# A limit of three gathers in flight while GpSimd issues gathers 3 to 10 of an expert lookup

## The edit

Before gathers 3 to 10 (numbered from 0) GpSimd also waits until the gather three places earlier has landed. Gathers 0 to 2 and those from 11 on are issued under the same conditions as before. Nothing else differs.

```diff
 ROWS, NEW_ROWS = len(ROW_KB), 11
 DIAGS = 4
+IN_FLIGHT = 3
...
                 if j == NEW_ROWS:
                     used_wait(eng, S, len(CHUNKS) - 1)
+                if IN_FLIGHT <= j < NEW_ROWS:
+                    eng.wait_ge(row_in[j - IN_FLIGHT], 16)
                 if j >= ROWS:
                     eng.wait_ge(S["added"], j - ROWS + 1)
```

## The computation

```python
def block(xt):                                        # 128 tokens
    q = (xt @ wq).reshape(128, PEER_HEADS, 2, PEER_HALF)          # 8 heads
    s = jnp.einsum('thpd,hpnd->thpn', q, subkeys)                 # 2 x 128 key scores a head
    v_top, i_top = lax.top_k(s, K)                                # K = 16
    ...
    best, pos = lax.top_k(cand..., K)
    experts = ...                                                 # 16 of 16,384 a head and token
    g = jax.nn.softmax(best, axis=-1)
    h = jnp.einsum('td,thkd->thk', xt, u[experts])
    act = jax.nn.gelu(h, approximate=False) * g
    return jnp.einsum('thk,thkd->td', act, v[experts])
```

## The kernel as it stood

| | |
|---|---|
| time, median of 3 runs | 624.79 us (624.51 to 625.39) |
| profiled execution: its own time / span of its slowest core | 628.5 us / 626.7 us |
| spans of the 8 cores | 621.5 to 626.7 us |
| TensorE (PE) busy | 502.9 us (80%) |
| VectorE (DVE) busy | 349.7 us (56%) |
| GpSimd (POOL) busy | 122.6 us (20%) |
| gathers (queue q0) | 134.23 MB, 64.0% of 16 DMA engines over the span |
| all DMA | 182.69 MB, mean 292 GB/s |
| chain that ended last | PE 45%, DMA 40%, DVE 8%, issue 4% |
| gather issue on GpSimd, mean | 949 ns, x127 |

### One profiled run, no edit

The page is one execution under the profiler, slowest core; times in us unless marked ns, Lnnn a source line. Parts: engine busy times, 40 slices in busy tenths (PEclk is TensorE's granted clock), DMA queues, the critical chain, the costliest instruction groups (busy, mean ns, idle before and its releaser), DMA issues.

```text
span 626.7 us, 5243 instructions; the slowest of 8 cores (621.5 to 626.7 us)
## 1 busy us (share of the span) xinstructions
PE 502.9 (80%) x1730; PEld 298.1 (48%) x1730; DVE 349.7 (56%) x834; ACT 195.9 (31%) x391; POOL 122.6 (20%) x133
## 2 busy tenths in 40 slices
PE   4999999999999886986785777768776777487694
PEld 3887878778748776432332333223322333233241
DVE  5915442679754747965655646645655563433443
ACT  4497633357723223231211221131131121111123
POOL 0000000000000511452233222322332223224200
PEclk9999999999999968998789787887878778979799
DMA  8999640349998699999999999999999999999993
GB/s 235 327 286 297 190 144 25 134 123 316 331 332 307 183 320 317 294 339 333 337 336 334 337 338 334 335 334 333 334 335 334 334 334 339 335 332 341 336 340 116
DMA packets 28683, 182.69 MB, mean 292 GB/s; under 512 B 3568, under 2 KB 4080, under 8 KB 8048
## 3 DMA queue, kind: packets, MB, share of 16 engines
q0 software_dynamic: 18576, 134.23, 64.0%
q1 hardware_dynamic: 10080, 48.12, 23.7%
HBM read 181.81 MB, written 0.52 MB: 291 GB/s over the span
## 4 chain that ended last, share of the span: by engine, by line
PE 45%; DMA 40%; DVE 8%; issue 4%; ACT 2%; POOL 0%; SPq 0%; DVEq 0%; POOLq 0%; ACTq 0%
DMA expert_rows<-experts,expert 39%; PE banks L737 14%; PE banks L196 7%; PE banks L197 6%; PE banks L198 6%; PE banks L489 5%; DVE expert_rows L1214 3%; PE banks L657 2%; DVE w_lo L938 1%; PE banks L470 1%; PE banks L625 1%; PE banks L606 1%; DMA w_raw<-first_weights 1%; DVE scores_diff L1080 1%; ACT diag L913 1%
## 5 line engine op out<-in xcount | busy, mean ns | idle before, releaser
L737 PE MATMUL banks<-expert_rows,diag 128*128 128x512 f32 x512 | 277.1, 704 | 99.0 <-ACT diag L913 99.0
L1214 DVE CUSTOM_DVE_ANT_0 expert_rows<-expert_rows,banks 128x1024 f32<-128x1024 f32 x128 | 155.4, 1220 | 159.1 <-DMA expert_rows<-experts,expert 158.8
L737 PEld LDWEIGHTS banks<-expert_rows,diag 128*128 128x128 f32 x512 | 112.8, 226 | 262.6 <-issue 137.8
L453 POOL DMA_INDIRECT expert_rows<-experts,expert x127 | 120.5, 949 | 469.4 <-PE banks L737 234.3
L907 ACT ACTIVATE act<-hidden,rstd_sb 128x4 f32<-128x4 f32 (+2 forms) x39 | 11.6, 296 | 227.2 <-DVE hidden L1214 227.2
L913 ACT ACTIVATE diag<-ident_sb,act_w 128x128 f32<-128x128 f32 x128 | 42.1, 391 | 73.4 <-DVE act_w L1219 70.4
L938 DVE TENSOR_TENSOR w_lo<-w_raw,w_hi 128x2048 fp32r<-128x2048 f32 (+2 forms) x23 | 48.4, 2104 | 25.4 <-ACT w_hi L747 25.2
L196 PE MATMUL banks<-w_hi,xT 128*128 128x512 f32 (+1 forms) x128 | 50.8, 397 | 8.5 <-DVE xT L938 8.5
L197 PE MATMUL banks<-w_lo,xT 128*128 128x512 f32 (+1 forms) x128 | 49.2, 385 | 0.0
L198 PE MATMUL banks<-w_hi,xT 128*128 128x512 f32 (+1 forms) x128 | 49.2, 384 | 0.0
L747 ACT ACTIVATE w_hi<-w_raw 128x2048 fp32r<-128x2048 f32 (+2 forms) x23 | 40.4, 1759 | 8.1 <-DMA w_raw<-first_weights 4.3
(11 more groups left out here) (192 smaller groups left out, 421.5 us busy)
## 6 DMA issues: line engine op xcount, KB each, us to landing
w_raw<-weights SPq DMA_DIRECT2D x32, 1024.0 KB, 10.1
x_raw<-x_rows SPq DMA_DIRECT2D x8, 512.0 KB, 15.0
x_gained<-x_near SPq DMA_DIRECT2D x8, 256.0 KB, 9.3
x_gained<-x_far SPq DMA_DIRECT2D x4, 512.0 KB, 14.1
expert_rows<-experts,expert POOLq DMA_INDIRECT x127, 27.0
gate_bias_sb<-gate_bias SPq DMA_DIRECT2D x1, 1024.0 KB, 4.9
subkeysT<-subkeys SPq DMA_DIRECT2D x1, 1024.0 KB, 11.9
w_raw<-first_weights SPq DMA_DIRECT2D x2, 256.0 KB, 5.1
```

The costliest lines, as they stand in the source:

```text
L453: eng.indirect_dma_start(rows[j % ROWS][:, :], None, experts, bass.IndirectOffsetOnAxis(expert[:, j:j + 1], 0)).then_inc(row_in[j % ROWS], 16)
L737: last = nc.tensor.matmul(bank[:, 2 + b, :], diag[j % DIAGS][:, :], rows[j % ROWS][:, D + b * 512:D + (b + 1) * 512], start=False, stop=j ...
L1214: nc.vector.tensor_tensor_reduce(out=u, in0=u, in1=x_ps, scale=1.0, scalar=0.0, op0=ALU.mult, op1=ALU.add, accum_out=hidden[:, j:j + 1]).t ...
```

## Forecast, written ahead of the run

The gather stream was taken to bound the kernel (DMA share 0.99, 335 GB/s); 1.7 to 2.8 us of DMA time back, less about 0.7 us, made 1.5 us: 623.3 us, between 619.5 and 626.5 us.

## Measured

Run time stayed within half a per cent, down by 0.29%.

Over 20 runs of each kernel the changed one takes 623.67 us (median) against 625.35 us before; the ratio is 0.9971, 95% interval 0.9961 to 0.9982, so it is faster by 0.29%. The executions that left the traces lie further apart than the medians, 628.5 us before and 622.19 us after (spans 626.7 and 620.4 us), so the difference of the two traces is not all due to the change; runs in which one die was disturbed are left out of the ratio.

A forecast was written before the change was run, and what follows sets the result against it.

The forecast's parts named there:

- The path from TensorE's lost time to the gather stream: TensorE's late work frees gathers 11 to 13 at 243.45 us, gather 14 at 253.99 us; DMA then drops to 264 GB/s.
- two wrong terms of the sum: 1.1 us lost at 216 to 220 us, counted as gain, and about 0.7 us for the added waits, counted as cost.
- about 6 us of TensorE's stall go: In the middle of one head's query product, about 6 us of stall go; 1.7 to 2.8 us of DMA time return.
- The hole alone: Slow DMA at 264 GB/s behind gather 14's late issue: 0.85 us lost, and as much again allowed around it.
- The further 1.1 us: DMA time lost at 216 to 220 us, where the rate is 244 GB/s, counted as part of what comes back.
- TensorE's own term: Stall that TensorE loses in the trickling query product and the change removes: about 6 us.
- the wait before eight gathers: Gathers 3 to 10 come one per 3.3 us against 3.13 us saturated: at most 1.4 us lost, part absorbed.
- TensorE's trickle: Single matmuls in one head's query product, gaps of 1.20 and 1.81 us, taken for instructions late through the flooded DMA.
- The strongest way to the other side: Landing stays near 11 us, one gather per 4 us, 7 us lost, some 3 absorbed: 628.5 us; slower by over 0.2%: 0.22.

The follow-up runs named there:

- second trace of the changed kernel: The changed kernel run again without further change, on a third chip: 631.9 us, ratio 0.9991 to the kernel before on that chip.
- second run of the kernel before: The kernel before, unchanged, run again on the third chip: 633.9 us, ratio 0.9987.

## Afterwards

### Why the prediction held, and which steps did not

The forecast was 623.3 us, 1.5 us faster than before; measured were 623.67 us, 1.7 us below the median of the kernel before in the same set of runs (625.35 us). The path from TensorE's lost time to the gather stream was right; that the size came out so close is partly luck, as two wrong terms of the sum offset each other (below).

Main cause of the measured outcome: while GpSimd issues eleven gathers in an unbroken row, TensorE loses some 6 to 10 us on the four cores of a die; that delays gathers 11 to 14, and the gather stream, which sets the end, runs at 280 to 328 GB/s instead of 336 to 341 between 250 and 264 us. On the stalled cores gather 11 left at 240.85 to 243.45 us, on the others of the same execution at 233.18 to 235.20 us. With the limit none of 16 cores in two traces stalled, without it 8 of 16 did; counted by die, as the stall comes by die, that is none of four against two of four. Over all eight traces, four with the limit and four with gathers in an unbroken row of eight or eleven, one die stalls in each of the latter and none in the former.

When TensorE was made to wait by a semaphore, until gather 3 had landed, the gain was gone: the ratio to the kernel before was 1.0035 (1.0008 to 1.0063) with the limit kept, and 1.004 (1.0021 to 1.0059) with only one of its eight waits left. On the chip of the latter the changed kernel itself stood at 0.9991 (0.9969 to 1.0014). So this wait, on all eight cores, costs 1.004 / 0.9991, some 0.5%, whether the other gathers are held back or not. That is more than the stall is seen to cost: on these chips some cores had a lower clock (0.81 at 200 to 212 us), and there the wait adds some 3 us to the kernel before, which in its trace on such a chip did not stall on them. On cores at full clock at 200 to 212 us the changed kernel was 0.9 us (0.3 to 1.5) shorter than the kernel before and the one with the wait put back 0.8 us longer; on the others the change gave nothing (629.3 us both times). On the first chip no core had the lower clock in the runs of the changed kernel that enter the ratio, which fits the clearer gain there. That the stall is the part the change gives back is shown in sign and place; that it is all of the 0.29% is not, since the stall differs between executions.

Step: about 6 us of TensorE's stall go, and only some 1.7 to 2.8 us of DMA time come back. Right in kind. With a wait of TensorE of 1 to 4 us, up to the landing of gather 2, the ratio stayed at 0.9979 (0.9961 to 0.9997) and the rate at 330 GB/s or more: gathers already in flight cover a delay of some 6 us of gather 14, and only what goes beyond it reaches the end. The hole alone was worth 2.0 us on the slowest core of the profiled run before, where the forecast had put 1.7 us. The further 1.1 us, which it saw lost at 216 to 220 us (244 GB/s) and which make the 1.7 to 2.8, can't be put down to the stall: core 5, which did not stall, moved 254 GB/s there, and a core of the second trace of the changed kernel 240 GB/s. TensorE's own term was too small: its last query product released gather 11 at 243.45 us, and the same work ended about 10 us earlier after the change, not 6. The stall put the next head back by 7.8 us (225.36 for 217.60 us), and that head then took 5.76 us instead of 3.74 us, as it ran at a granted clock of 0.5, the lower of the two levels, until about 229 us.

Step: the wait before eight gathers costs up to 1.4 us, about 0.7 us of it at the end. Not found. It was priced from a landing time of at least 8.9 us, the shortest on core 3, plus 1 us to issue; on core 6 of the same execution the shortest was 5.7 us. The gathers did come one per 3.6 us (gather 3 at 213.74 us, gather 10 at 238.93 us: 25.19 / 7), yet between 212 and 250 us the cores moved 316 to 326 GB/s with the limit and 315 to 328 on the four cores that had not stalled without it. Three gathers in flight keep the DMA busy; the slower pace is the rate that the DMA gave in this stretch anyway. This cost of 0.7 us and the 1.1 us at 216 to 220 us, of which the sum of 1.5 us takes about half, have opposite signs, and neither was borne out; so they cancel in the sum.

Step: TensorE's trickle is that of instructions that arrive late through the flooded DMA. Not borne out. On core 3 of the kernel before the larger of the two instruction queues, taken for TensorE's by its size, brings a packet at 205 us and the next at 229 us, after the last gap (1.81 us, ending at 223.05 us), so no such packet ended the trickle there. Of the eight stalled cores in two traces six have the packet only behind the last gap, and two in the same us in which the trickle ends, so a part of it on those two isn't ruled out. Also, it was not TensorE alone that was late. Timelines of the kernel before: TensorE and ScalarE on core 3, then ScalarE on core 6, which did not stall; the copy (L747) waits for the end of the same query product:

```profile
core 3 of [0, 1, 2, 3, 4, 5, 6, 7], span 626.7 us
...
213.33 0.61 PE L724 MATMUL banks<-subkeysT,q2T 128*128 128x128 f32 x4
...
220.14 0.38 ACT L747 ACTIVATE q2T<-banks 128x256 f32<-128x256 f32 x1 [10.60 <-remote]
...
core 6 of [0, 1, 2, 3, 4, 5, 6, 7], span 621.5 us
...
212.84 0.38 ACT L747 ACTIVATE q2T<-banks 128x256 f32<-128x256 f32 x1 [3.99 <-PE banks L489]
```

On core 3 TensorE had gone on to the next product at 213.33 us, and ScalarE still started 6.8 us later; on core 6 it started as soon as TensorE was through. The profile names no instruction of the core as what ended the wait ("remote"), so either TensorE's signal or ScalarE's own instruction came late. The Trainium skill ("Runtime: NRT & Kernel Launch", section "Instruction fetch mechanics") says that an engine's instructions come in blocks of 16 KiB over a DMA queue of its own while the block before runs; the trace agrees in size (0.23 MB in 14 packets). Gaps matmul by matmul, as the rows show them, don't look like a wait for one such block. What holds TensorE and ScalarE back stays open.

The strongest way to the other side, a landing time near 11 us with a gather per 4 us, did not come: the pace was 3.6 us, and the stream lost nothing by it.

Of the 6.3 us between the two profiled spans, the medians keep 1.7. The rate from 300 to 570 us, where the two kernels are alike, was 335 GB/s before and 337 after on their slowest cores, which alone makes 270 x 2 / 337 = 1.6 us; cores that had not stalled were shorter by 1.3 us (core 6) to 5.1 us (core 5) too. That part is taken for the difference between executions; no run shows its cause.

### What to carry to other kernels

A deep queue of transfers hides only so much: ask how long what is in flight lasts when the next issue is late, and count only the delay beyond it (here some 6 us were free, 10 us were not). When a producer fills its queue in one burst, look on all cores at what other engines do in that stretch; three in flight kept this stream as full as a row of eleven issued back to back did, and leaving only the first of the eight waits gave a gain too (ratio 0.9953, 0.9921 to 0.9984, on another chip). Compare the cores of one trace with each other: four with the stall and four without were the best control here, better than the two traces, which differ by more than the change. And where the slowest core sets the time, ask on which cores a change can act: here it helped cores at full clock, and on a chip where the slowest core of the changed kernel mostly (in 10 of 12 runs) had a lower one the ratio stayed at 0.9991.

### What the runs showed of the hardware

The stall comes by die: in both traces of the kernel before four cores of one die had it and the four of the other not, once cores 0 to 3, once cores 4 to 7, with matmuls coming at steps of some 0.73 us or twice that (217.91, 219.38, 220.12, 220.86 us on core 3). All eight stalled cores had a granted clock of 1.00 (2.4 GHz) at 200 to 212 us; of the eight others four had 1.00 and four 0.81. The clock does not decide it, though: with only the first of the eight waits left a shorter stall came on four cores at 0.81. Waits of ScalarE of up to 12 us with no releaser in the core, between 205 and 240 us, mark the stall: in each of the four traces with an unbroken row the four cores of exactly one die have them, and in the four traces with the limit no core has one. Later in the kernel, with a median of 27 us from issue to landing and a gather of 1.05 MB every 3.1 us at 335 GB/s, some 8.6 gathers are in flight (an estimate), about as many as at the end of the burst, where 11 were issued and some 3 MB had come. Yet no core of these two traces shows a matmul gap over 0.25 us without a releaser there; the number in flight alone does not bring the stall.

Besides full speed and half of it, the rows show 0.81 in a stretch of dense matmuls (200 to 212 us): on whole dies, as on all eight cores of the run with the single wait and on cores 0 to 3 of the second run of the kernel before, and on two cores of a die beside two at 1.00, as on cores 6 and 7 of the second run of the changed kernel. A query product of 32 matmuls then takes 4.45 us instead of 3.74 us. The Trainium skill ("TensorE: Matmul & The Clock Gate", section "Seeing it yourself", the note on the peak-current limiter) says that this limiter takes a whole die to 13/16 of the clock, 81%. The figure agrees with these rows; that it takes the whole die does not, and in the first two traces of this case no core had it at 200 to 212 us.
